# Order of the latents and finer waits in a two-layer attention and feed-forward stage

**Profile.** The page is one execution under the profiler, slowest core; times in us unless marked ns, Lnnn a source line. Parts: engine busy times, 40 slices in busy tenths (PEclk is TensorE's granted clock), DMA queues, the critical chain, the costliest instruction groups (busy, mean ns, idle before and its releaser), DMA issues.

```text
span 3368.9 us, 38114 instructions
## 1 busy us (share of the span) xinstructions
PE 3174.9 (94%) x15150; PEld 2268.0 (67%) x15150; DVE 1373.5 (41%) x1843; ACT 1071.1 (32%) x1787; POOL 328.7 (10%) x262
## 2 busy tenths in 40 slices
PE   6989999979999989989999999998998999999998
PEld 3867777854444438765777688786775677768876
DVE  5676344340101044544334533334554433543323
ACT  3245332220000024445333322213444533232212
POOL 2455020000000001101110000000211110000000
PEclk8988999979999999999999999999999999999999
DMA  6011443449999962110122232233111122222222
GB/s 220 26 51 53 173 145 105 152 186 397 409 409 409 409 225 76 51 52 32 63 69 95 68 100 88 81 95 90 63 51 40 46 68 82 94 75 88 96 79 76
DMA packets 266257, 436.76 MB, mean 130 GB/s; under 512 B 9696, under 2 KB 180192, under 8 KB 265312
## 3 DMA queue, kind: packets, MB, share of 16 engines
q1 hardware_dynamic: 266080, 434.32, 36.3%
HBM read 432.19 MB, written 2.10 MB: 129 GB/s over the span
## 4 chain that ended last, share of the span: by engine, by line
PE 56%; DVE 4%; ACT 2%; DVEq 1%; issue 1%; DMA 0%; ACTq 0%; SPq 0%
PE bank L2258 46%; PE bank L2319 2%; PE bank L2336 2%; PE bank L2355 1%; PE bank L2295 1%; PE bank L1898 1%; PE bank L2350 1%; DVE ring_r L2592 1%; ACT ring_r L2459 1%; PE bank L2325 1%; DVE layers_norm_rstd L1930 0%; DVE layers_work L2709 0%; DMA ring<-in_w_in 0%; DVE layers_negmax L2626 0%; DVEq L2627 0%
## 5 line engine op out<-in xcount | busy, mean ns | idle before, releaser
L2258 PE MATMUL bank<-experts_x_hi_r,ring_r 128*128 128x512 f32 x1720 | 574.3, 399 | 7.0 <-DVE ring_r L2592 7.0
L2258 PE MATMUL bank<-x_r,ring_r 128*128 128x512 f32 x1376 | 545.0, 396 | 0.0
L2592 DVE TENSOR_TENSOR ring_r<-ring,ring_r 128x2048 fp32r<-128x2048 f32 (+2 forms) x162 | 324.5, 2003 | 440.5 <-ACT ring_r L2459 439.5
L2459 ACT ACTIVATE ring_r<-ring 128x2048 fp32r<-128x2048 f32 (+2 forms) x162 | 272.6, 1683 | 499.2 <-PE bank L2258 478.0
L2258 PE MATMUL bank<-layers_work_r,ring_r 128*128 128x512 f32 x1312 | 393.2, 401 | 9.2 <-DVE layers_work_r L2733 9.2
L2258 PEld LDWEIGHTS bank<-experts_x_hi_r,ring_r 128*128 128x128 f32 x1720 | 322.7, 188 | 109.0 <-issue 25.2
L2258 PE MATMUL bank<-ring_r 128*128 128x512 f32 (+1 forms) x1224 | 387.2, 377 | 0.0
L2258 PEld LDWEIGHTS bank<-layers_work_r,ring_r 128*128 128x128 f32 x1312 | 250.2, 191 | 78.7 <-DVE layers_work_r L2733 10.1
L2258 PEld LDWEIGHTS bank<-x_r,ring_r 128*128 128x128 f32 x1376 | 258.3, 188 | 62.7 <-issue 1.0
L2771 POOL TENSOR_TENSOR layers_p<-layers_p,layers_recip 128x512 f32<-128x512 f32 (+2 forms) x160 | 145.3, 925 | 1587.2 <-DVEq L2636 1587.2
L2258 PEld LDWEIGHTS bank<-ring_r 128*128 128x128 f32 x1224 | 223.6, 188 | 46.7
(11 more groups left out here) (400 smaller groups left out, 4801.1 us busy)
## 6 DMA issues: line engine op xcount, KB each, us to landing
ring<-in_w_in SPq DMA_DIRECT2D x74, 1024.0 KB, 5.1
ring<-in_w_ffn_in SPq DMA_DIRECT2D x44, 1024.0 KB, 5.0
mixer_kept<-in_w_up SPq DMA_DIRECT2D x33, 1024.0 KB, 18.3
mixer_kept<-in_w_down SPq DMA_DIRECT2D x28, 1024.0 KB, 18.5
mixer_kept<-in_w_gate SPq DMA_DIRECT2D x27, 1024.0 KB, 18.5
ring<-in_w_gate SPq DMA_DIRECT2D x24, 1024.0 KB, 18.4
ring<-in_w_down SPq DMA_DIRECT2D x23, 1024.0 KB, 18.4
ring<-in_w_ffn_out SPq DMA_DIRECT2D x32, 704.0 KB, 4.5
```

The costliest lines, as they stand in the source:

```text
L2258: last = pe.matmul(out, lhs, rhs, start=start and k == 0, stop=stop and k == len(pairs) - 1)
L2459: act.activation(r32(whole(key, hi_at(i, key))), whole(key, raw_at(i, key)), ACT.Identity).then_inc(slab_round, 1)
L2592: dve.tensor_tensor(r32(tile), tile, r32(hi), ALU.subtract).then_inc(done, 1)
```

**Starting point.**

- time, median of 3 runs: 3366.3 us (3364.46 to 3368.14)
- span of the profiled execution, first to last instruction: 3368.9 us
- mean granted TensorE clock, share of full speed: 0.971
- TensorE matmul busy: 3174.9 us (94%)
- VectorE busy: 1373.5 us (41%)
- ScalarE busy: 1071.1 us (32%)
- GpSimd busy: 328.7 us (10%)
- DMA, mean over the span: 130 GB/s

**Computes.**

```python
x = layer_norm(x, ln_in_g, ln_in_b)
for l in range(2):
    proj = einsum('bsd,de->bse', x, w_in[l])
    (na_q, na_k, na_v, df_q, df_k, df_v, m_cq, m_ckv, m_kr, gate_pre) = split(proj)   # m_cq 384, m_ckv 256, m_kr 32 wide
    na_out = neighbourhood_attention(na_q, na_k, na_v, na_rpb[l])
    df_out = diff_attention(df_q, df_k, df_v, ...)
    mla_out = latent_attention(m_cq, m_ckv, m_kr, ...)
    gates = sigmoid(gate_pre + b_gate[l])                                             # three of 1024
    merged = sum over b of gates[b] * (out_b @ w_branch[l, b])
    x = layer_norm(DN_ALPHA * x + merged @ w_out[l])
    gu = x @ w_ffn_in[l]                                                              # 2816 gates, 2816 ups
    x = layer_norm(DN_ALPHA * x + (silu(gu[:2816]) * gu[2816:]) @ w_ffn_out[l])

def latent_attention(c_q, c_kv, k_rope, ...):
    q = rms_norm(c_q, q_norm_g) @ w_qb        # 8 heads of 64, and of 32 that are rotated
    kv = rms_norm(c_kv, kv_norm_g) @ w_kvb    # keys and values
    ...
```

**Modification.** The key-value latents take the first two of the six latent tiles (the weight columns are laid out in that order), and the mean of their squares is asked for right behind them; the query latents and their mean follow. The first value product waits for the two key-value latents alone, and the first rotary query for the query latents. Two key products move ahead of the first query products. In the first branch product of each branch, the first `wo` and the first `fo`, the one wait for all input tiles becomes a wait for each input tile, ahead of the three matmuls that read it.

```diff
-    latent = [("feat", "lat", m) for m in range(6)] + [("msq", "q"), ("msq", "kv"), ("swap", "kr", 0)]
-    latent += [("mv", t) for t in range(TT)] + [("flip",), ("qn", 0), ("kn", 0), ("qr", 0), ("kn", 1), ("swap", "qr", 0)]
+    latent = [("feat", "lat", 0), ("feat", "lat", 1), ("msq", "kv")] + [("feat", "lat", m) for m in range(2, 6)]
+    latent += [("msq", "q"), ("swap", "kr", 0)] + [("mv", t) for t in range(TT)]
+    latent += [("kn", 0), ("kn", 1), ("flip",), ("qr", 0), ("qn", 0), ("swap", "qr", 0)]
...
-LATENT_ROOT = {"q": 6, "kv": 9}
+LATENT_ROOT = {"q": 10, "kv": 6}
+LATENTS = {"kv": (0, 2), "q": (2, 3)}
...
-                def chain(out, pairs, start=True, stop=True):
+                def chain(out, pairs, start=True, stop=True, parts_done=None):
                     for k, (lhs, rhs) in enumerate(pairs):
+                        if parts_done is not None and k % 3 == 0:
+                            pe.wait_ge(parts_done[0], parts_done[1] + k // 3 + 1)
                         last = pe.matmul(out, lhs, rhs, start=start and k == 0, stop=stop and k == len(pairs) - 1)
...
                         else:
-                            pe.wait_ge(copied, i * COPIES + copy_no[("kn", a)] + 1)
+                            pe.wait_ge(copied, i * COPIES + max(copy_no["qn", a], copy_no["kn", a]) + 1)
...
-                        first, n, mat = (0, 3, "mean_q") if e[1] == "q" else (3, 2, "mean_kv")
-                        pe.wait_ge(latent_squared, i * LATENT + first + n)
+                        (first, n), mat = LATENTS[e[1]], "mean_" + e[1]
+                        pe.wait_ge(latent_squared, i * LATENT + sum(LATENTS[e[1]]))
...
-                        if e == ("mv", 0):
-                            pe.wait_ge(latent_done, i * LATENT + LATENT)
+                        if e in (("mv", 0), ("qr", 0)):
+                            pe.wait_ge(latent_done, i * LATENT + sum(LATENTS["kv" if kind == "mv" else "q"]))
...
                     elif kind == "branch":
-                        if e[2] == 0:
-                            pe.wait_ge(heads_split, i * 12 + 4 * e[1] + 4)
                         by_feature(e, (e[2] % 2) * P, [tile("heads_hi", k) for k in range(4)],
-                                   [heads_out[:, e[1], k, :] for k in range(4)])
+                                   [heads_out[:, e[1], k, :] for k in range(4)],
+                                   (heads_split, i * 12 + 4 * e[1]) if e[2] == 0 else None)
                     elif kind == "wo":
-                        if e[1] == 0:
-                            pe.wait_ge(merged_split, i * KD + KD)
                         by_feature(e, (e[1] % 2) * P, [tile("merged_hi", m) for m in range(KD)],
-                                   [tile("merged", m) for m in range(KD)])
+                                   [tile("merged", m) for m in range(KD)], (merged_split, i * KD) if e[1] == 0 else None)
...
                     elif kind == "fo":
-                        if e[1] == 0:
-                            pe.wait_ge(hidden_split, i * KF + KF)
...
-                                         start=hh == 0, stop=hh == 1)
+                                         start=hh == 0, stop=hh == 1,
+                                         parts_done=(hidden_split, i * KF + hh * n) if e[1] == 0 else None)
```

More of the change, by code:

```diff
@@ L2271, in three, with by_feature @@
                             for a, b in ((lhs[k], rhs[k]), (lhs[k], rhs_lo[k]), (lhs_lo[k], rhs[k]))]
-                def by_feature(key, c0, rhs, rhs_lo):
+                def by_feature(key, c0, rhs, rhs_lo, parts_done=None):
                     slab = slabs_of(key)[0] if key[0] != "fu" else ("ffn", key[1])
@@ L2280, in by_feature @@
                     chain(core.ps(key)[:, :], three([hi[:, k, c0:c0 + P] for k in range(n)], [lo[:, k, c0:c0 + P] for k in range(n)],
-                                                    rhs, rhs_lo)).then_inc(banks.put(key), 1)
+                                                    rhs, rhs_lo), parts_done=parts_done).then_inc(banks.put(key), 1)
                 def couple(keys, fresh):
@@ L2404, in layer @@
                         need(("mla", 0), ("mla", 1))
-                        if e == ("mv", 0):
-                            pe.wait_ge(latent_done, i * LATENT + LATENT)
+                        if e in (("mv", 0), ("qr", 0)):
+                            pe.wait_ge(latent_done, i * LATENT + sum(LATENTS["kv" if kind == "mv" else "q"]))
                         wq, wkv = (flat[:, raw_at(i, ("mla", j)):raw_at(i, ("mla", j)) + n].rearrange("p (k n) -> p k n", k=k)
                                    for j, n, k in ((0, 3 * 768, 3), (1, 2 * D, 2)))
-                        ckv, cols = [tile("lat", 3 + k) for k in range(2)], slice(e[1] * P, (e[1] + 1) * P)
+                        ckv, cols = [tile("lat", k) for k in range(2)], slice(e[1] * P, (e[1] + 1) * P)
                         if kind == "mv":
@@ L2415, in layer @@
                             c0 = 512 * (kind == "qr") + e[1] * P
-                            emit(e, [wq[:, k, c0:c0 + P] for k in range(3)], [tile("lat", k) for k in range(3)])
+                            emit(e, [wq[:, k, c0:c0 + P] for k in range(3)], [tile("lat", 2 + k) for k in range(3)])
                     elif kind == "branch":
-                        if e[2] == 0:
-                            pe.wait_ge(heads_split, i * 12 + 4 * e[1] + 4)
                         by_feature(e, (e[2] % 2) * P, [tile("heads_hi", k) for k in range(4)],
-                                   [heads_out[:, e[1], k, :] for k in range(4)])
+                                   [heads_out[:, e[1], k, :] for k in range(4)],
+                                   (heads_split, i * 12 + 4 * e[1]) if e[2] == 0 else None)
                     elif kind == "wo":
-                        if e[1] == 0:
-                            pe.wait_ge(merged_split, i * KD + KD)
                         by_feature(e, (e[1] % 2) * P, [tile("merged_hi", m) for m in range(KD)],
-                                   [tile("merged", m) for m in range(KD)])
+                                   [tile("merged", m) for m in range(KD)], (merged_split, i * KD) if e[1] == 0 else None)
                     elif kind == "norm":
@@ L2706, in layer @@
                     elif kind == "msq":
-                        dve.wait_ge(latent_root_done, i * 2 + (e[1] == "kv") + 1)
+                        dve.wait_ge(latent_root_done, i * 2 + (e[1] == "q") + 1)
                         root = work_tile(LATENT_ROOT[e[1]])
@@ L2710, in layer @@
                         dve.drain()
-                        first, gain, k = (0, "mla_q_norm_g_2", 3) if e[1] == "q" else (3, "mla_kv_norm_g_2", 2)
+                        (first, k), gain = LATENTS[e[1]], f"mla_{e[1]}_norm_g_2"
                         for j in range(k):
@@ L2939, in lay_out @@
     kr, none = w[:, :, lat:lat + ROPE_D], np.zeros((LAYERS, D, ROPE_D), np.float32)
-    g["w_in_2"] = np.concatenate([w[:, :, :lat], kr, none, kr, none, w[:, :, lat + ROPE_D:]], axis=2)
+    g["w_in_2"] = np.concatenate([w[:, :, :3072], w[:, :, 3072 + QRANK:lat], w[:, :, 3072:3072 + QRANK], kr, none, kr, none,
+                                  w[:, :, lat + ROPE_D:]], axis=2)
     g["w_ffn_in_2"] = f("w_ffn_in_2").reshape(LAYERS, D, 2, KF, P).transpose(0, 1, 3, 2, 4).reshape(LAYERS, D, 2 * FF)
```

**After the run.** Change in run time: -1.2%.

The kernel after takes 3328.26 us (median of 4 runs, 3325.06 to 3330.46) against 3365.38 us before (median of 4), a ratio of 0.9883 with a 95% interval of 0.9869 to 0.9897: 37.1 us faster, where 30 us were forecast. The time lies 0.7 us under the low end of the range. The profiled execution took 3330.46 us, its span is 3328.7 us, 40.2 us shorter than the span before, and the mean granted clock rose from 0.971 to 0.978.

The account below looks back on a forecast made before the run. The prediction took TensorE to bound the kernel: 29.4 us of waits + 4 us for the clock - 3 us given back = 30 us off, so 3336 us, between 3329 and 3350.

Parts of the forecast that it names:

- That what TensorE idles is what can be won: TensorE is busy 30.0 of 30 us in the feed-forward stretch, so its three waits, 29.4 us in all, can be won.
- the price of the waits in front of the first output product and the first feed-forward output: Both waits, 4.6 and 2.3 us a layer, go, since 4.9 and 14.6 us of matmuls precede the last tile.
- That the clock falls behind a wait: Behind the old wait in front of the value products the clock is down (0.82); without it 2 us a layer, 4 us.
- That the wait in front of the value products goes, with 1 to 2 us a layer given back: The 15.6 us of waits before the value products go; the query part on VectorE takes 3 us back.
- That the branch products give nothing: At the branch products no row shows TensorE waiting for a branch's heads, so that part is worth nothing.
- That 84 tile waits might each hold up a weight load, for 40 us, the strongest way to a slower kernel: In branch, output and feed-forward products, each tile wait delays a weight load 0.48 us: 40 us, 3376 us; slower 0.03.

**Why the kernel became 37 us faster and not 30.**

The main cause: the change takes away three waits that TensorE, the engine that bounds these two layers, met once a layer (in front of the value products, of the first output product and of the first feed-forward output), and with each wait the stretch at half clock that stood behind it. The idle part is 29.4 us, less 3.7 us that come back as a wait of 1.9 us a layer in front of a transpose. The clock part is about 14 us: with the waits left as they were and TensorE kept busy in them by matmuls of no use, the kernel was 14.6 us faster (ratio 0.9956, interval 0.9943 to 0.9968). A wait that both kernels have, in front of the gates, met the lower clock only after the change and took 1.6 us back in the profiled execution. Together 29.4 - 3.7 + 14 - 1.6 = 38 us, against 37.1 us measured. The two profiled spans differ by 40.2 us, of which 2.2 us lie in the first block, which is the same code.

Point by point:

- *That what TensorE idles is what can be won.* Right for idle time, and not all. The mis-sized term is the price of the waits in front of the first output product and the first feed-forward output. The forecast put in their idle time, 4.6 and 2.3 us a layer, 13.8 us in all, and nothing for the clock behind them. With these waits split by tile and the latents left in the old order the kernel became 21.9 us faster (ratio 0.9933, interval 0.9919 to 0.9946); by the starts of the same matmuls 7.1 to 7.3 us at the output product and 4.0 us at the feed-forward output. The difference, about 2.6 and 1.7 us a layer or 8.6 us in all, is more than the 7.1 us by which the forecast was short. The other misses nearly cancel (2.1 us too little for the clock behind the longest wait, 0.7 us too little given back, 1.6 us lost in front of the gates), and what is left over lies within the spread of the runs (34.7 to 44.1 us by the interval).
- *That the clock falls behind a wait.* The mechanism was right, its reach was not: the forecast counted it behind the longest wait alone, 2 us a layer, where 2.9 and 3.2 us came back when that wait was filled with matmuls. The profile before shows it behind all three: granted clock 0.73, 0.75 and 0.84 in the 10 us behind waits of 7.8, 4.6 and 2.3 us, and in those 10 us 33 and 37 matmuls of the output and feed-forward products where 43 or 44 go through at full clock. The rows that the forecast went by held no clock for the two shorter waits. Such matmuls count as busy, so the table of waits does not hold their price.
- *That the wait in front of the value products goes, with 1 to 2 us a layer given back.* Right: with the new order of the latents alone the kernel became 19.2 us faster (ratio 0.9935, interval 0.992 to 0.9951), 8.7 and 9.0 us by the trace, where 16.6 us were forecast. That the sum comes so near is in part luck: too little for the clock (4 us against 6.1) and too little given back (3 us against 3.7) offset each other in part. The two key-value scalings end 25 us ahead of the value products, and the query part gives back 1.9 us a layer, at a transpose that waits for a softmax behind it on VectorE.
- *That the branch products give nothing.* Right: TensorE had no wait for a branch's heads before, and with the waits by tile alone no lead is gained between the latents and the output product of the first layer.
- *That 84 tile waits might each hold up a weight load, for 40 us, the strongest way to a slower kernel.* Not so: a product with a wait ahead of every three matmuls ran 44 matmuls in 10 us, 0.227 us each, at the steady pace of 0.231 us.

With 2.6 and 1.7 us more a layer at the two shorter waits the forecast would have been 3327 us, below the low end of its own range (3329 us): the range left no room for a clock that falls behind all three waits.

The Trainium skill's page TensorE: Matmul & The Clock Gate, in its Part 1, lists two states of TensorE's clock, 1.2 GHz for an engine that has idled and 2.4 GHz for a busy one. The traces agree as far as they go: the granted clock stands at 0.50 or 1.00 of full speed at any moment (a figure between them is the mean of a stretch), and behind these three waits it fell in 11 of the 12 cases in which they were left empty (6 in the kernel before, 6 in the two runs that kept some of them), and in none of the 6 in which they were filled.

**What to carry to other kernels.**

On the engine that bounds the kernel, price a wait as its idle time plus the slower matmuls behind it: ask for the granted clock and the count of matmuls in the stretch behind every wait that a change removes, the short ones too (here 4.6 us of idling cost 7.2 us, and 2.3 us cost 4.0 us). A wait for all tiles of a long accumulating chain is best split so that each tile is awaited ahead of the matmuls that read it, which cost nothing measurable here (44 matmuls in 10 us with such waits, 0.227 us each, against 0.231 us in a stretch without them). Where a wait can't be taken away, matmuls that fill it can win back the part behind it (14.6 us here).

**What the runs showed of the hardware that was not expected.**

The clock can fall after a very short wait, and the same wait does not always bring it down. In the kernel after, TensorE waits 1.75 us for a weight tile at 1725 us, and the clock is down behind it; the timeline of TensorE (start, length) shows it in the pitch of the matmuls, 1.28 us for three (1726.50 to 1727.78), or 0.427 us each, and from 1729 us on 0.69 us for three (1729.00 to 1729.69), or 0.23 us each:

```profile
1725.02 0.50 PE L2262 MATMUL bank<-experts_x_hi_r,ring_r 128*128 128x512 f32 x1 [1.75 <-DVE ring_r L2592]
...
1726.50 0.63 PE L2262 MATMUL bank<-x_r,ring_r 128*128 128x512 f32 x1
...
1727.78 0.63 PE L2262 MATMUL bank<-x_r,ring_r 128*128 128x512 f32 x1
...
1729.00 0.40 PE L2262 MATMUL bank<-x_r,ring_r 128*128 128x512 f32 x1
...
1729.69 0.40 PE L2262 MATMUL bank<-x_r,ring_r 128*128 128x512 f32 x1
```

Busy time by stretch, about the 10 us behind this wait, before and after: the same wait, at a clock of 1.00 before and of 0.83 after, which took back 1.6 us of what the change won in this execution:

```profile
1735.00:1745.00 10.00, 9.22 (x55) 7.46 (x56) 4.91 (x7) 2.83 (x4) 0.00 (x0) 1.00 0.32 105
```

```profile
1725.00:1735.00 10.00, 9.98 (x51) 8.05 (x52) 4.15 (x6) 2.83 (x4) 0.00 (x0) 0.83 0.34 105
```

Each of the five traces has this wait of 1.75 us once a layer, and it brought the clock down in 3 of the 10 cases: in the first layer of the kernel after and of the run with the new order of the latents alone, and in the second layer with the waits by tile alone (0.83 in the 10 us from 2772.80 us). With the new order of the latents alone, the wait of 2.3 us in front of the feed-forward output brought the clock down in the first layer (0.84) and left it at 1.00 in the second. So in these traces a short wait pays its price in one place and not in another, and a change can shift the price to a wait that it does not touch. That it is the moment of the wait that decides is not shown. The Trainium skill's page TensorE: Matmul & The Clock Gate, Part 1, says that what the clock gate watches runs on its own schedule and not from the kernel's start, so that the point of change differs from run to run; the two layers of one run that differ fit that, and no run here shows the schedule itself.
